# Attention keys projected in turned form, weights stationary; rotary partner by on-chip DMA; logits over 64 rows

### Which function is being tuned?

```python
proj = x @ w_in                      # x 1024 x 1024, w_in 1024 x 3656
q, k, v, qi, ki, wi, gate_b, gate_c, h = split(proj)        # q, k, v, qi: 8 heads x 64; ki 64; wi 8
q, k, qi, ki = (rope(t) for t in (q, k, qi, ki))            # [x1*c - x2*s, x2*c + x1*s] in each head
score = sum_h wi[h] * relu(qi[h] @ ki.T)                    # masked to keys not after the query
idx = top_k(score, 256)                                     # per query
attn = softmax(q[h] @ k[idx, h].T / 8) @ v[idx, h]
conv = gate_b * causal_conv3(gate_c * h)
mix = concat(rmsnorm(attn), rmsnorm(conv)) * gain
x = layernorm(2**0.25 * x + mix @ w_out)
x = layernorm(2**0.25 * x + (silu(x @ w_gate) * (x @ w_up)) @ w_down)      # width 2816
```

### What was edited?

x is loaded with keys in two halves of 512 instead of eight blocks of 128. For keys, the weight columns (four tiles of 128 channels) are stationary and 512 positions of x move, so keys come out turned, two heads to a tile: `ka0` to `ka3` are the four channel tiles of the first half, accumulated together in four PSUM banks as the chunks of x and of the weights land; `kb0` to `kb3` are those of the second half, one after another, behind `qi`. The key transposes go. GpSimd multiplies a tile by sines and by cosines; between them four DMAs exchange the 32-row groups of the sine product on chip, and GpSimd adds. High and low parts of keys lie in tiles of their own over 128 partitions. Logits are computed for two heads at a time, in 64-row matmuls, three products instead of two over 128 rows; the order of logits, convolution inputs and softmax transposes changes. The diff is cut to its core:

```diff
--- before.py
+++ after.py
-    names = [("k", 0), ("k", 1), ("x", 0), ("k", 2), ("x", 1), ("k", 3), ("ki", 0), ("x", 2)]
-    names += [("x", b) for b in range(3, NB)] + [("qi", i) for i in range(4)]
+    names = [(kind, i) for i in range(4) for kind in ("xa", "k")]
+    names += [("ki", 0)] + [(kind, i) for kind in ("xb", "qi") for i in range(4)]
...
-OPENING = [(AT[kind, i], half) for kind, i, half in
-           (("x", 0, 0), ("k", 0, 0), ("k", 0, 1), ("x", 1, 0), ("k", 1, 0), ("k", 1, 1), ("x", 0, 1), ("k", 2, 0),
-            ("k", 2, 1), ("x", 1, 1), ("k", 3, 0), ("k", 3, 1))]
-OPENING_STEPS = [(0, 0), (0, 1), (1, 0), (1, 1), (0, 2), (1, 2), (0, 3), (1, 3), (0, 4), (0, 5), (1, 4), (1, 5),
-                 (0, 6), (1, 6), (0, 7), (1, 7)]
+OPENING = [(AT[kind, i], half) for i in range(2) for half in range(2) for kind in ("xa", "k")]
...
+KEYS = [f"ka{m}" for m in range(CT)] + [f"kb{m}" for m in range(CT)]
+KEY = {name: n for n, name in enumerate(KEYS)}
+UNITS = (KEYS[:CT] + ["qi"] + KEYS[CT:] + ["q"] + [f"v{b}" for b in range(5)] + ["b"] + [f"v{b}" for b in range(5, NB)])
...
-        x_hi = at("x_hi", X, [P, NB, KT, P], F32R)
-        x_lo = at("x_lo", X + 32 * KB, [P, NB, KT, P], F32R)
+        x_hi = at("x_hi", X, [P, 2, KT, SEQ // 2], F32R)
+        x_lo = at("x_lo", X + 32 * KB, [P, 2, KT, SEQ // 2], F32R)
...
-        k_hl = at("k_hl", KH, [P, NB, HEADS, P], F32R)
+        k_raw = at("k_raw", KH, [P, 2, CT, SEQ // 2], F32)
+        k_lo = at("k_lo", KH, [P, 2, CT, SEQ // 2], F32R)
+        k_hi = at("k_hi", KH + 16 * KB, [P, 2, CT, SEQ // 2], F32R)
...
+            def swap(name):
+
+                u = KEY[name]
+                sp.wait_ge(key_sined, u + 1)
+                if u >= 2:
+                    sp.wait_ge(key_rotated, u - 1)
+                for to, source in ((0, 32), (32, 0), (64, 96), (96, 64)):
+                    sp.dma_start(key_partner[u % 2][to:to + 32, :], key_sine[u % 2][source:source + 32, :]
+                                 ).then_inc(key_swapped[u % 2], 16)
...
+            sp.dma_start(cos_own[:], rope_own[0]).then_inc(rope_loaded, 16)
+            sp.dma_start(sin_own[:], rope_own[1]).then_inc(rope_loaded, 16)
+            low_made(sp, AT["xa", 2])
             sp.dma_start(cos_turned[:], rope_turned[0]).then_inc(rope_turned_loaded, 16)
+            low_made(sp, AT["k", 2])
             sp.dma_start(sin_turned[:], rope_turned[1]).then_inc(rope_turned_loaded, 16)
             for c in range(AT["q", 0], AT["q", 2]):
                 load(c)
+            swap("ka0")
+            swap("ka1")
             sp.wait_ge(ki_rotated, 1)
             sp.dma_start(scores[:], causal).then_inc(causal_loaded, 16)
             sp.dma_start(chan, params[:, 0:20]).then_inc(par_loaded, 16)
             sp.dma_start(norm1, params[:, 20:36]).then_inc(par_loaded, 16)
-            for c in range(AT["q", 2], AT["b", 0]):
+            for c in range(AT["q", 2], AT["v", 0]):
                 load(c)
+            for name in KEYS[2:7]:
+                swap(name)
...
+            def first_keys():
+
+                for k in range(KT):
+                    x, w, part = AT["xa", k // 2], AT["k", k // 2], k % 2
+                    high_made(x, part)
+                    high_made(w, part)
+                    hi, lo = (weight_part("k", k, n, AW) for n in range(2))
+                    for m in range(CT):
+                        pe.matmul(unit_bank(f"ka{m}"), hi[:, m * P:(m + 1) * P], x_hi[:, 0, k, :], start=(k == 0), stop=False)
+                    opening_low_made(x, part)
+                    for m in range(CT):
+                        pe.matmul(unit_bank(f"ka{m}"), hi[:, m * P:(m + 1) * P], x_lo[:, 0, k, :], start=False, stop=False)
+                    opening_low_made(w, part)
+                    for m in range(CT):
+                        mm = pe.matmul(unit_bank(f"ka{m}"), lo[:, m * P:(m + 1) * P], x_hi[:, 0, k, :], start=False,
+                                       stop=(k == KT - 1))
+                        if k == KT - 1:
+                            mm.then_inc(proj_ready, 1)
...
+            def second_keys(name, between=None):
+
+                bank_free(name)
+                dst, cut = unit_bank(name), slice(int(name[2]) * P, (int(name[2]) + 1) * P)
+                for k in range(KT):
+                    c = AT["k", k // 2]
+                    hi, lo = (weight_part("k", k, n, AW)[:, cut] for n in range(2))
+                    keys = x_hi[:, 1, k, :], x_lo[:, 1, k, :]
+                    for i, (part, key) in enumerate(((hi, keys[0]), (hi, keys[1]), (lo, keys[0]))):
+                        for other in (between or {}).get(3 * k + i, ()):
+                            other()
+                        mm = pe.matmul(dst, part, key, start=(k == 0 and i == 0), stop=(k == KT - 1 and i == 2))
...
-            turns = {name: [lambda name=name: turn(name)] for name in TURNS}
             dot = [lambda i=i: dots(i) for i in range(HEADS)]
-            for b, k in OPENING_STEPS:
-                project(f"k{b}", steps=[k])
+            halves = range(KT // 2), range(KT // 2, KT)
+            first_keys()
             index_keys(0)
-            project("k2")
             index_keys(1)
-            index_keys(2)
-            index_keys(3)
-            project("qi", {6: turns["k0"]})
-            project("k3", {21: turns["qi"]})
-            project("k4", {17: turns["k1"], 18: dot[0:1], 22: dot[1:2]})
-            project("k5", {2: dot[2:3], 7: dot[3:4], 8: turns["k2"], 12: dot[4:5], 16: dot[5:6], 21: dot[6:7]})
-            halves = range(KT // 2), range(KT // 2, KT)
-            project("k6", {2: dot[7:8], 4: [lambda: project("q", steps=halves[0])], 8: turns["k3"]})
-            project("k7", {8: turns["k4"]})
+            project("qi")
+            second_keys("kb0")
+            second_keys("kb1", {0: [lambda: turn("qi")], 22: dot[0:1]})
+            second_keys("kb2", {2: dot[1:2], 7: dot[2:3], 12: dot[3:4], 16: dot[4:5], 21: dot[5:6]})
+            second_keys("kb3", {2: dot[6:7], 7: dot[7:8], 8: [lambda: project("q", steps=halves[0])]})
             project("q", steps=halves[1])
-            project("v0", {8: turns["k5"]})
-            project("v1", {16: turns["k6"]})
+            project("v0")
+            project("v1")
...
-                    pe.wait_ge(q_doubled, 1)
-                if i >= 2:
-                    pe.wait_ge(logits_ready, i - 1)
+                    pe.wait_ge(key_low, len(KEYS))
+                else:
+                    pe.wait_ge(logits_ready, 2 * pair)
                 for half in range(2):
-                    dst = D[i % 2][:, half * 512:half * 512 + 512].rearrange("p (b s) -> p b s", s=P)
-                    keys = k_hl[:, 4 * half:4 * half + 4, i, :]
-                    pe.matmul(dst, q_hi[:, i, :], keys, start=True, stop=False)
-                    mm = pe.matmul(dst, q_lo[:, i, :], keys, start=False, stop=True)
-                mm.then_inc(s_ready, 1)
+                    n = slice(half * 512, half * 512 + 512)
+                    for query, keys, first, last in ((q_hi, k_hi, True, False), (q_hi, k_lo, False, False),
+                                                     (q_lo, k_hi, False, True)):
+                        for odd, side in enumerate((lower, upper)):
+                            mm = pe.matmul(D[odd][:, n], query[side, pair, :], keys[side, half, pair, :], start=first, stop=last)
+                            if last and half == 1:
+                                mm.then_inc(s_ready, 1)
...
+            conv_input("c", range(CT))
+            conv_input("h", range(0, 2))
             logits(1)
-            conv_input("c")
-            conv_input("h")
-            for h in range(HEADS):
-                turn_probs(h)
-                if h + 2 < HEADS:
-                    logits(h + 2)
-                if h >= 2:
-                    values(h // 2 - 1, h % 2)
-                if h == HEADS - 2:
-                    conv_squares()
+            conv_input("h", range(2, 3))
+            turn_probs(0)
+            conv_input("h", range(3, 4))
+            turn_probs(1)
+            logits(2)
+            turn_probs(2)
+            values(0, 0)
+            turn_probs(3)
+            values(0, 1)
+            logits(3)
...
+            copy_out("ka0")
+            copy_out("ka1")
             highs(AT["q", 0])
-            turned_high("k0")
-            act.wait_ge(ki_ready, NB // 2)
+            copy_out("ka2")
+            copy_out("ka3")
+            act.wait_ge(ki_ready, 2)
             act.activation(ki_part[:], KI[upper, :], ACT.Copy).then_inc(ki_part_out, 1)
             copy_out("qi")
             highs(AT["q", 2])
             act.wait_ge(ki_rotated, 1)
             act.activation(ki_hl[lower, :], ki_raw[:], ACT.Copy).then_inc(ki_high, 1)
+            key_highs("ka0")
+            key_highs("ka1")
...
+            def sine(name):
+
+                u = KEY[name]
+                pool.wait_ge(proj_out, UNIT[name] + 1)
```

(145 more changed lines are left out.)

319 lines of the change are left out of this document (155 added, 164 removed).

### Where does the old version spend its time?

How to read it: one execution, slowest core, us unless ns; L and a number is a source line. 1 busy time by engine, 2 the same in 40 slices (tenths; PEclk the granted TensorE clock), 3 DMA queues, 4 the chain that set the end, 5 groups by cost and what they waited for, 6 DMA issues and landing times.

```text
span 296.8 us, 4392 instructions; the slowest of 8 cores (294.0 to 296.8 us)
## 1 busy us (share of the span) xinstructions
PE 284.2 (96%) x1616; PEld 238.7 (80%) x1616; DVE 246.2 (83%) x372; ACT 173.1 (58%) x247; POOL 99.2 (33%) x88
## 2 busy tenths in 40 slices
PE   7899999999999999999998999999999999999990
PEld 7588986787878888888997788978888888888880
DVE  1748689799999999999947878799899888988945
ACT  3666565666545241713069878277777877777720
POOL 1016039985099963410109894600000000000000
PEclk9999999999999999999999999999999999999998
DMA  6999925206950216950099259999999999999702
GB/s 137 342 304 316 254 69 138 78 1 151 306 182 2 78 63 184 285 171 0 5 264 273 98 155 264 325 314 353 330 350 311 311 350 343 336 342 317 209 2 71
DMA packets 18757, 62.21 MB, mean 210 GB/s; under 512 B 2352, under 2 KB 2864, under 8 KB 18736
## 3 DMA queue, kind: packets, MB, share of 16 engines
q1 hardware_dynamic: 18736, 61.93, 67.6%
HBM read 61.40 MB, written 0.52 MB: 209 GB/s over the span
## 4 chain that ended last, share of the span: by engine, by line
PE 81%; DMA 10%; DVE 3%; issue 1%; POOL 1%; SPq 1%; ACT 1%; DVEq 0%; POOLq 0%; ACTq 0%
PE banks L644 26%; DMA raw<-wqi 7%; PE banks L907 7%; PE banks L911 7%; PE banks L908 7%; PE banks L595 5%; PE banks L698 5%; PE banks L597 5%; PE banks L596 5%; DMA raw<-wstream 3%; PE banks L793 3%; PE banks L780 2%; PE banks L669 2%; SPq L558 1%; PE banks L681 1%
## 5 line engine op out<-in xcount | busy, mean ns | idle before, releaser
L644 PE MATMUL banks<-w_hi,x_hi 128*128 128x512 f32 x144 | 57.5, 399 | 1.8 <-DVE x_lo L469 1.2
L644 PE MATMUL banks<-w_hi,x_lo 128*128 128x512 f32 x144 | 57.3, 398 | 0.0
L644 PE MATMUL banks<-w_lo,x_hi 128*128 128x512 f32 x144 | 56.7, 393 | 0.0
L451 ACT ACTIVATE w_hi<-raw 128x1024 fp32r<-128x1024 f32 (+1 forms) x52 | 52.6, 1053 | 4.3 <-DMA raw<-wqi 2.5
L461 DVE TENSOR_TENSOR w_lo<-raw,w_hi 128x1024 fp32r<-128x1024 f32 (+1 forms) x40 | 50.2, 1291 | 5.1 <-ACT w_hi L451 4.8
L1312 DVE TENSOR_SCALAR_CACHE_REDUCE mask<-scores,small 128x1024 bf16<-128x1024 f32 x31 | 39.6, 1278 | 1.0
L1171 POOL TENSOR_TENSOR small<-small 128x1 f32<-128x1 f32 x4 | 4.2, 1047 | 101.2 <-DVE small L1413 101.2
L907 PE MATMUL banks<-w_hi,x_hi 128*128 128x512 f32 x88 | 35.7, 406 | 0.5 <-DVE x_lo L1449 0.5
L461 POOL TENSOR_TENSOR w_lo<-raw,w_hi 128x1024 fp32r<-128x1024 f32 x12 | 29.4, 2467 | 16.3 <-ACT w_hi L451 15.2
L911 PE MATMUL banks<-w_hi,x_lo 128*128 128x512 f32 x88 | 34.8, 395 | 0.0
L908 PE MATMUL banks<-w_lo,x_hi 128*128 128x512 f32 x88 | 34.5, 392 | 0.0
(11 more groups left out here) (182 smaller groups left out, 577.1 us busy)
## 6 DMA issues: line engine op xcount, KB each, us to landing
raw<-wstream SPq DMA_DIRECT2D x58, 512.0 KB, 11.1
raw_b<-wstream SPq DMA_DIRECT2D x20, 512.0 KB, 13.8
raw_s<-wstream SPq DMA_DIRECT2D x16, 512.0 KB, 12.3
raw<-wqi SPq DMA_DIRECT2D x4, 520.0 KB, 19.7
raw<-wstream SPq DMA_DIRECT2D x6, 256.0 KB, 7.6
raw_x<-xs SPq DMA_DIRECT2D x3, 512.0 KB, 15.3
raw_s<-xs SPq DMA_DIRECT2D x2, 512.0 KB, 11.5
gains<-norms SPq DMA_DIRECT2D x2, 512.0 KB, 18.9
```

The lines of the kernel that those rows point to most:

```text
L451: act.activation(high, whole, ACT.Copy).then_inc(w_high, 1)
L644: mm = pe.matmul(dst, row, part, start=first, stop=last)
```

### How long did it take before?

| | |
|---|---|
| median of 3 runs | 300.25 us (300.12 to 300.92) |
| profiled execution, its own time | 298.89 us |
| its span on the slowest core | 296.8 us |
| spans of the 8 cores | 294.0 to 296.8 us |
| TensorE clock granted, per core | 0.992 to 0.997 |
| busy: TensorE / VectorE / ScalarE / GpSimd | 284.2 / 246.2 / 173.1 / 99.2 us |
| chain that ended last, TensorE / DMA / VectorE | 81% / 10% / 3% |
| read from HBM | 61.40 MB, 209 GB/s over the span |

### What did the forecast say?

The prediction took TensorE to set the pace where the change acts, with VectorE's search ending only about 3 us ahead of need. Its terms, 2.4 + 3.5 + 1.8 - 3 - 0.7 = 4.0 us gained, gave 296.2 us, range 292.8 to 300.2.

### Faster or slower?

The edit cost 3.8% of the run time.

| | before | changed |
|---|---|---|
| median | 300.92 us (5 runs, 300.12 to 301.84) | 317.41 us (5 runs, 311.74 to 332.5) |
| of runs with the clock undisturbed | 300.92 us | 312.1 us (311.74 and 312.54) |
| profiled execution, its own time | 298.89 us | 312.54 us |
| spans of its 8 cores | 294.0 to 296.8 us | 305.8 to 310.7 us |
| clock granted, per core | 0.992 to 0.997 | 0.975 to 0.985 |

The changed kernel takes 1.0381 times as long (95% interval 1.0342 to 1.042, from the second line), some 11.5 us more. Cores of one execution can be granted different clocks, so the runs further on are compared by cores at the same granted clock.

What follows compares the result with a forecast made beforehand.

Steps and rivals of the forecast that it cites:

- The opening: First key products on TensorE: 96 matmuls in a row from about 7 us, 2.4 us gained.
- Key transposes: On TensorE: eight key transposes of 0.44 us each go, 3.5 us gained.
- Logits: 32 matmuls become 48 of 64 rows; if halves overlap, 24 slots replace 32, 1.8 us gained.
- the rest of it: Softmax stage: the term for less contention for ScalarE, put at minus 0.7 us in the sum of gains.
- the cost: Index queries 3 us later, GpSimd rotating two key tiles first: 3 us more waiting there and at first dots.
- Its end stays near 149 us: VectorE's search: starts about 5 us later, but splitting keys over 128 partitions returns that, so its end hardly moves.
- The way to slower: 64-row matmuls serial, 3.7 us lost instead of 1.8 gained; index queries 3 us later; near 302 us; slower: 0.13.

### Why was the prediction wrong?

The main cause: rotating turned keys needs a partner from other partitions, and the change fetches it by DMAs. These exchanges and the key tiles that they serve stand, in the one issue queue and in GpSimd's order, ahead of work that TensorE needs. TensorE's waits rose from 4.7 to 18.0 us a core in the mean, and its granted clock fell from 0.995 to 0.979, which is up to another 5 us of a full clock (0.021 x 308 less 0.005 x 296). Against these 18.3 us stand some 7.1 us gained, which leaves 11.2 of the 12.7 us by which the mean core is longer. With the exchanges alone left out, cores at a full clock (a mean of 0.97 or more) took 298.2 us, against 305.2 for the changed kernel on the same chip and 296.4 for the kernel before: 7.0 of 8.8 us. That is two cores against four, with ranges that don't overlap (296.8 and 299.7 against 302.9 to 309.1); at lower clocks, on 30 cores, it is 2.4 and 4.0 us less. Even so not all of the harm is the exchanges': without them the kernel was still 1.8 us slower than before, in spite of what the change gains, and on cores with a mean clock of 0.84 half of the loss stayed (2.3 of 4.7 us).

Point by point:

- The opening, predicted to gain 2.4 us, gained 1.8: 96 products ran without a gap, but from 7.6 us and not from 7, to 29.9 us, where the kernel before would have been at 31.7.
- Key transposes, 3.5 us: they are gone, and nothing contradicts their price of 0.44 us each. With the first of them TensorE was 2.9 us ahead at 43.0 us; the other seven are 3.1 us.
- Logits: the bet that 64-row matmuls of two heads run together held. A pair of heads takes 12 matmuls in 1.58 us, where 8 at 0.232 us took 1.86, 1.1 us gained over four pairs; 1.8 was predicted. The Trainium skill says the same in TensorE: Matmul & The Clock Gate, Part 3: small-K matmuls in distinct row groups run concurrently; the trace agrees, one pair per 0.23 us. The stage from the first logits to the output projection was no shorter for it, 40.2 instead of 39.9 us, so the rest of it took 1.4 us more, where 0.7 was predicted.
- **The step that failed** is the cost, "3 us more of waiting at the turn of the index queries and first dots". That wait alone was 5.0 us on the slowest core. The rope tables had landed only at 37.5 us, GpSimd then worked on two key tiles and waited 2.35 us for an exchange, and the index queries, copied out at 43.8 us, were taken up at 47.96. Half a clock followed: twelve matmuls of 0.43 us instead of 0.23, 2.4 us. And the prediction stopped there. It saw exchanges queued behind weight loads, and never the loads that stand behind an exchange, nor what late dot products hold up: value weights issued at 79.3 instead of 68.1 us, gate weights from 99.0 instead of 71.0, and behind them ScalarE, which waited 10.18 us for the last key tile and then for the gate weights before it copied a value block out. TensorE waited 9.5 us more there (4.4, 3.9 and 1.2), and its clock fell to 0.88 and 0.78 in the two stretches of 10 us behind 100 us.
- Not all of that delay is the exchanges'. The value weights take the place of the index operands and wait for the last dot product, which started at 76.8 instead of 67.7 us, so some 9 of their 11.2 us are late dot products and 2 the exchange. With no exchange at all they were still issued at 78.4 us on a core at 0.84, as in the changed kernel (78.6).
- "Its end stays near 149 us", of the search: it was predicted to start 5 us later and to win that back. It started 7.9 us later (79.0 instead of 71.0), won some 4 us back and waited 2.5 us for the last value block, so the mask was done at 155.6 us instead of 149.0. By then TensorE had become the later one.
- The way to slower that the prediction named was serial 64-row matmuls, 5.5 us, and 3 us more of delay. These terms add up to 304.7 us, not to the 302 that it gave. The first didn't come true, and the second was too small.

How strongly order in the queue can act is shown by one pair of kernels run side by side. Rotating the index queries first, with every exchange but the last still ahead of the value loads and the last ahead of the gate loads, held the value loads 12 us past the last dot product, and that kernel took 332.25 us; with the index queries in their place and only the last exchange moved behind the gate loads it was 319.68. The pair differs in both, so the 12.6 us are not the held loads' alone. What each of the two, the late index queries and the held loads, costs alone at a full clock stays open: no such core was granted to the run that would have told them apart.

### What carries over to other kernels?

A DMA that waits for an engine delays every DMA issued behind it: for each one put into a queue of loads, find the next loads, when they are due, and when its producer will be ready. And it doesn't help to put it behind bulk loads issued just before it: here its result came 10.8 us after its first issue, instead of 3.9 to 5.1. Where a change lengthens a side chain, follow it to the next resource it frees, not only to its next reader: here late dots meant late value weights.

### What did the runs show of the hardware?

- A small exchange on chip is four DMAs of 64 KB, each with a median of 2.0 us from issue to landing. From the first issue to GpSimd's use of the result it took 3.9 to 5.1 us where GpSimd waited for it, and 10.8 us behind 2 MB of loads from HBM in the same queue. The Trainium skill, DMA: Bandwidth & Descriptors, section Queues, rings and completion order, says that descriptors of a queue are consumed in ring order on each DMA engine; the trace agrees.
- Cores fell to a lower clock far more often under the new shape. On two chips the kernel before had 66 of 112 cores at a clock over 0.97, the changed kernel and its variants 14 of 264, run in turn with it; in the runs of the result the changed kernel had 30 of 40. Stretches of such a core of the changed kernel:

```profile
10.00:20.00 10.00, 10.00 (x41) 8.25 (x41) 7.09 (x8) 6.35 (x8) 0.00 (x0) 0.86 0.96 310
...
120.00:160.00 40.00, 40.00 (x187) 33.88 (x186) 32.56 (x69) 7.54 (x12) 6.33 (x4) 0.81 0.31 109
200.00:240.00 40.00, 38.46 (x211) 31.90 (x210) 36.98 (x56) 26.91 (x39) 7.54 (x4) 1.00 0.99 333
```

  The clock settles at 0.81 early on and comes back later. The Trainium skill, TensorE: Matmul & The Clock Gate, Part 1, tells of a peak-current limiter that takes a whole die to 13/16 (0.8125) of the clock. The level in the trace agrees; that it takes the whole die does not always hold, as from 240 to 280 us two cores of this die had 0.81 and the other two 1.00. Whether the gapless opening brings it on wasn't tried. It is no part of the 3.8%, which was measured on executions of the changed kernel whose cores all had a clock of 0.971 or more.
